# Top-k threshold search on VectorE: the interval's middle kept in scaled units, compared inside a two-input count

### Which function is being tuned?

```python
top_k = min(TOPK_MAX, S // 4)                       # 256
logits = jnp.einsum('bthd,bsd->bths', qib.astype(jnp.float32), k_idx_f)
iscore = jnp.einsum('bth,bths->bts', wib.astype(jnp.float32), jax.nn.relu(logits))
iscore = jnp.where(causal[None], iscore, NEG)
_, sel = lax.top_k(iscore, top_k)
...
y_att = dsa_sparse_attention(q, k, v, q_i, k_i, w_i) * jax.nn.silu(g_att)
y_conv = conformer_conv(u_glu, w_dw[l], b_dw[l], g_cnorm[l], b_cnorm[l], w_pw2[l], b_pw2[l]) * jax.nn.silu(g_conv)
y = jnp.concatenate([y_att, y_conv], axis=-1) @ w_out[l]
x = x + gate[:, None, :] * rmsnorm(y, g_post[l])
```

### What was edited?

The search keeps `middle`, the interval's middle divided by 2^(bit+1), so that it starts at 0.5. A round first computes `doubled` = 2 * middle - 0.5 (or - 1.0 at bit 0), which is not waited for; the count becomes a `scalar_tensor_tensor` that multiplies each digit by 2^-(bit+1) and compares it with `middle`, read as a tensor of stride 0 along the row; and one step, (cnt >= wanted) + doubled, gives the next middle. The rounds at which VectorE does its other work are renumbered.

```diff
--- before.py
+++ after.py
@@ -43,9 +43,9 @@
 QUARTER = 2 * P
 PRODS = 4
 
-U_ROUND = {1: 0, 3: 1, 5: 2, 8: 3}
+U_ROUND = {1: 0, 4: 1, 7: 2, 10: 3}
 Q_ROUND = {15: 0, 16: 1}
-CONV_ROUND = 20
+CONV_ROUND = 23
 GC_ROUND = 29
 
 GA_AFTER = {1: (0,), 3: range(1, 5), 5: (5,), 7: (6,), 13: (7,)}
@@ -194,7 +194,7 @@
         ms, rstd, pw8 = scratch(TB), scratch(TB), scratch(TB)
         kb, kib, wi, qb = scratch(1), scratch(1), scratch(NI), scratch(NI)
         cand, cnt, drop, wanted, sign, theta, signs, limit = (scratch(1) for _ in range(8))
-        found, step_up, tiny = (scratch(1) for _ in range(3))
+        found, doubled, tiny, middle = (scratch(1) for _ in range(4))
         mx, nb = scratch(2), scratch(2)
         pick = scratch(NI)
         denom, rden = scratch(NH), scratch(NH)
@@ -1237,7 +1237,7 @@
             halves_of = xs[:].bitcast(U16)
             rounds = [0]
 
-            def count(digit, at_least):
+            def between_counts():
 
                 r = rounds[0]
                 if r in U_ROUND:
@@ -1248,26 +1248,27 @@
                     conv_sum()
                 if r == GC_ROUND:
                     conv_gate()
-                link(V.tensor_scalar(tie[:], digit, at_least, None, ALU.is_ge, ALU.add, accum_out=cnt))
-
-            count(xs[:], 0.0)
+
+            between_counts()
+            link(V.tensor_scalar(tie[:], xs[:], 0.0, None, ALU.is_ge, ALU.add, accum_out=cnt))
             link(V.tensor_scalar(sign, cnt, float(TOPK), 2.0, ALU.is_ge, ALU.mult))
             link(V.tensor_scalar(sign, sign, -1.0, None, ALU.add))
             V.tensor_scalar(upper[:], xs[:].bitcast(BF16)[:, 1::2], sign, 0.0, ALU.mult, ALU.add)
-            V.memset(cand, float(1 << 14))
+            V.memset(middle, 0.5)
 
             link(V.tensor_scalar(wanted, sign, TOPK - (T + 1) / 2, (T + 1) / 2, ALU.mult, ALU.add))
 
             def search_bit(digit, bit, out):
 
                 rounds[0] += 1
-                count(digit, cand)
-                link(V.tensor_scalar(step_up, cnt, wanted, float(1 << bit), ALU.is_ge, ALU.mult))
-                back = (1 << bit) / 2 if bit else 1
-                link(V.tensor_scalar(out, cand, step_up, float(-back), ALU.add, ALU.add))
+                between_counts()
+                V.tensor_scalar(doubled, middle, 2.0, -0.5 if bit else -1.0, ALU.mult, ALU.add)
+                link(V.scalar_tensor_tensor(out=tie[:], in0=digit, scalar=0.5 ** (bit + 1),
+                                            in1=middle.broadcast_to([P, T]), op0=ALU.mult, op1=ALU.is_ge, accum_out=cnt))
+                link(V.tensor_scalar(out, cnt, wanted, doubled, ALU.is_ge, ALU.add))
 
             for bit in range(14, -1, -1):
-                search_bit(upper_int, bit, cand)
+                search_bit(upper_int, bit, middle if bit else cand)
             link(V.tensor_scalar(tie[:], upper_int, cand, None, ALU.is_gt, ALU.add, accum_out=cnt))
             V.scalar_tensor_tensor(out=lower[:], in0=upper_int, scalar=cand, in1=halves_of[:, 0::2],
                                    op0=ALU.is_equal, op1=ALU.mult)
@@ -1275,13 +1276,13 @@
             V.tensor_scalar(tiny, cand, 128.0, 2.0 * T, ALU.is_lt, ALU.mult)
             link(V.tensor_tensor(wanted, wanted, cnt, ALU.subtract))
             link(V.tensor_tensor(wanted, wanted, tiny, ALU.add))
-            V.memset(cand, float(1 << 15))
+            V.memset(middle, 0.5)
             link(V.scalar_tensor_tensor(out=found, in0=found, scalar=float(np.finfo(np.float32).tiny), in1=found, op0=ALU.is_ge,
                                         op1=ALU.mult))
             link(V.tensor_tensor(found, found, sign, ALU.mult))
             lower_bits = drop.bitcast(I32)
             for bit in range(15, -1, -1):
-                search_bit(lower[:], bit, cand if bit else lower_bits)
+                search_bit(lower[:], bit, middle if bit else lower_bits)
 
             V.tensor_tensor(theta.bitcast(I32), lower_bits, found.bitcast(I32), ALU.bitwise_or).then_inc(s_theta, 1)
             dve.wait_ge(s_theta, 1)
```

### What did one profiled run look like?

The page is one execution under the profiler, slowest core; times in us unless marked ns, Lnnn a source line. Parts: engine busy times, 40 slices in busy tenths (PEclk is TensorE's granted clock), DMA queues, the critical chain, the costliest instruction groups (busy, mean ns, idle before and its releaser), DMA issues.

```text
span 188.9 us, 3241 instructions; the slowest of 8 cores (182.6 to 188.9 us)
## 1 busy us (share of the span) xinstructions
PE 166.1 (88%) x1196; PEld 134.3 (71%) x1196; DVE 125.3 (66%) x271; ACT 93.1 (49%) x208; POOL 69.1 (37%) x111
## 2 busy tenths in 40 slices
PE   0179999998999799999999999899998998999850
PEld 0048888996777689999999999746567445777610
DVE  1400429485623235998999999999999998866232
ACT  3040644742543244447967962227762955774120
POOL 2999700000400102227896999021876600000010
PEclk9999999986589859888899999999999999999995
DMA  6999999999999999991099943800000085000003
GB/s 128 273 325 305 338 329 318 374 329 335 357 330 354 335 357 323 350 341 55 3 258 252 313 180 111 338 0 2 0 0 3 0 312 243 0 3 0 0 0 113
DMA packets 6351, 37.72 MB, mean 200 GB/s; under 512 B 704, under 2 KB 832, under 8 KB 3904
## 3 DMA queue, kind: packets, MB, share of 16 engines
q1 hardware_dynamic: 6336, 37.52, 59.4%
HBM read 36.99 MB, written 0.52 MB: 199 GB/s over the span
## 4 chain that ended last, share of the span: by engine, by line
PE 48%; DVE 37%; ACT 4%; DMA 4%; issue 3%; DVEq 0%; POOLq 0%; POOL 0%; SPq 0%; ACTq 0%
DVE tie L1251 18%; PE psum L460 11%; PE psum L575 8%; PE psum L437 6%; DMA scale_w<-w_scale 4%; PE psum L786 4%; DVE small L1267 3%; DVE small L1265 3%; PE psum L776 3%; PE psum L755 3%; PE psum L518 2%; PE psum L452 2%; ACT sc L1033 2%; DVE sc L1313 2%; PE psum L627 2%
## 5 line engine op out<-in xcount | busy, mean ns | idle before, releaser
L460 PE MATMUL psum<-kvp,xt 128*128 128x192 f32 x128 | 25.2, 355 | 1.0 <-ACT kvp L835 1.0
L1407 POOL TENSOR_TENSOR yp<-yp,prod 128x256 f32<-128x256 f32 x32 | 24.1, 754 | 4.8 <-ACT prod L923 2.6
L460 PEld LDWEIGHTS psum<-kvp,xt 128*128 128x128 f32 x128 | 22.9, 207 | 2.6 <-ACT kvp L835 1.4
L575 PEld LDWEIGHTS psum<-h,ag_w 128*128 128x128 f32 x128 | 20.8, 219 | 0.4
L923 ACT ACTIVATE prod<-u,colt 128x128 f32<-128x128 f32 x64 | 20.1, 392 | 1.8 <-POOL yp L1407 1.1
L575 PE MATMUL psum<-h,ag_w 128*128 128x158 f32 x128 | 21.0, 332 | 0.0
L1251 DVE TENSOR_SCALAR_CACHE_REDUCE tie<-lower,small 128x1024 f16<-128x1024 uint16 x16 | 20.5, 1278 | 0.5
L1251 DVE TENSOR_SCALAR_CACHE_REDUCE tie<-upper,small 128x1024 f16<-128x1024 int16 x15 | 19.2, 1278 | 0.4
L1117 DVE TENSOR_TENSOR sqacc<-sqacc,sq 128x1024 f32<-128x1024 f32 x7 | 8.7, 1240 | 9.2 <-ACT sq L842 9.0
L1033 ACT ACTIVATE sc<-sc,small 128x1024 f32<-128x1024 f32 x8 | 9.2, 1149 | 7.8 <-DVE small L1315 7.7
L437 PE MATMUL psum<-scale_w,c_pad 128*32 128x256 f32 x64 | 5.1, 447 | 8.8 <-DMA scale_w<-w_scale 8.8
(11 more groups left out here) (210 smaller groups left out, 362.7 us busy)
## 6 DMA issues: line engine op xcount, KB each, us to landing
scale_w<-w_scale SPq DMA_DIRECT2D x4, 1024.0 KB, 15.1
xt<-x_t SPq DMA_DIRECT2D x8, 512.0 KB, 19.4
shift_w<-w_shift SPq DMA_DIRECT2D x4, 1024.0 KB, 25.7
ag_w<-w_ag SPq DMA_DIRECT2D x4, 1024.0 KB, 23.8
gate_w<-w_gate SPq DMA_DIRECT2D x8, 512.0 KB, 9.3
wo<-w_out SPq DMA_DIRECT2D x2, 2048.0 KB, 8.6
q_w<-w_q SPq DMA_DIRECT2D x1, 2048.0 KB, 28.6
gc_w<-w_gc SPq DMA_DIRECT2D x1, 2048.0 KB, 18.3
```

Source lines behind the costliest of these rows:

```text
L460: last = nc.tensor.matmul(psum[:, b // 2, (b % 2) * KV:(b % 2 + 1) * KV], xt[:, j, b * P:(b + 1) * P], kvp[:, j % 2, :], start=(j == 0 and ...
L575: ins = nc.tensor.matmul(psum[:, AG_BANK[b], 0:EXT], ag_w[:, b, k, :], h[:, k, :], start=(k == 0), stop=(k == KC - 1))
L1407: add = G.tensor_tensor(yp[:, cs, :], yp[:, cs, :], part, ALU.add)
```

### How long did it take before?

| what | value |
|---|---|
| median of 3 runs | 189.73 us (189.19 to 189.82) |
| the profiled execution's own time | 190.68 us |
| its span on the slowest core (cores: 182.6 to 188.9) | 188.9 us |
| PE busy | 166.1 us (88%) |
| DVE (VectorE) busy | 125.3 us (66%), 271 instructions |
| ACT (ScalarE) busy | 93.1 us (49%) |
| POOL (GpSimd) busy | 69.1 us (37%) |
| chain that ended last | PE 48%, DVE 37%, ACT 4%, DMA 4%, issue 3% |

### What was expected?

VectorE's back-to-back counts to the search's end at 145.05 were taken as the bound. Undisturbed 5.3 us gained, but turns with GpSimd put `conv_sum` near 139 and the search's end near 157, 12 later: 201 us, range 192 to 208.

### Did it help?

The edit cost 7.0% of the run time.

The kernel got slower: 202.92 us median (202.37 to 203.33, 4 runs) against 189.56 us (189.19 to 189.82, 4 runs), a ratio of 1.070 (95% interval 1.065 to 1.075). The forecast was 201 us, 192 to 208.

The account below looks back on a forecast made before the run.

Parts of the forecast that it names:

- exclusive turns: VectorE's two-SBUF-input counts beside GpSimd's tap sums: one engine's instruction ends before the other's starts, one 754 ns addition per round.
- what one dependent step less is worth: VectorE's 31 search rounds, undisturbed: one 0.25 us step fewer, less 0.07 for doubling and 0.01 for the count, 5.3 us gained.
- the round beside an addition: A VectorE search round while GpSimd adds: about 1.93 us against 1.82 before, letting through one addition, about 0.65 of it work.
- when `conv_sum` comes: Some 23 of GpSimd's 36 instructions done near 128; the other 13 x 0.86 = 11 put it near 139 instead of 121.57.
- what follows: Behind the search's end near 157, 12 later: scores queued behind the convolution's mean may add a little, idle waits absorb some.
- The strongest way to the other side: In the counts, the one-column stride-0 operand takes no turn from GpSimd: 5.3 us gained, end near 184.5; chance of faster 0.09.

### Why was the prediction right, and where its sum was not?

**The main cause.** The kernel took 202.92 us instead of 189.56. The new count reads both its inputs from SBUF, and such an instruction of VectorE and an addition of GpSimd take turns. The count kept GpSimd's additions of the convolution's taps back: 1196 ns each instead of 754, and the sum of the convolution's two parts, `conv_sum`, which VectorE makes when they are done, began 54.7 us after the search's first count (the sign count) instead of 44.7. TensorE's work on the convolution waits for that sum, and the loss of clock and time behind it is told below. With the same algebra, the same two-input count and the same round numbers, but the one-column operand in PSUM, the additions took 755 ns, the sum came at 45.5, and the end at 113.4 to 114.1 us after the sign count, where the kernel before has 111.2 to 112.2 and the change 123.7 to 127.8. With that count alone put into the kernel before, the additions took 1164 ns and the end was at 126.1 to 127.5. By the Trainium skill, "SBUF — State Buffer", section "Who interferes with whom", a VectorE instruction with two SBUF inputs contends with a GpSimd instruction that reads SBUF, and one with at most one SBUF input outside the two-port modes doesn't; 1196 against 755 ns agrees with both halves.

**Foreseen: exclusive turns, read from three rows.** The kernel before already had two-input instructions beside the additions: 1.80 us for a full-width one, 0.55 for a one-column subtraction whose neighbour took 0.16. The prediction read both as waits for a turn and said that the counts would bring turns in every round. The turns came; but it was GpSimd that waited. The traces bear out the reading of the full-width instruction: in that same execution it took 1.28 or 1.29 us on five of the eight cores and 1.63 to 1.80 on the other three. They don't test that of the subtraction, which took 0.55 to 0.57 on every core of every kernel, always beside additions.

**Foreseen: what one dependent step less is worth.** 5.3 us over 31 rounds was forecast. With the operand in PSUM the search ended 61.5 us after the sign count instead of 67.2 to 68.2, so 5.7 to 6.7. The two-input count is even shorter than the old one, 1210 against 1278 ns. For the rounds behind `conv_sum` the forecast took 1.62 us, where its own terms give 1.82 - 0.17 = 1.65; undisturbed rounds took 1.64, and the slip is worth 0.3 us.

**Mis-sized: the round beside an addition.** 1.93 us was taken, with the count waiting for some 0.65 of an addition's 0.75, a share that no row gave. Measured: 1.67. Between one count's end and the next one's start lie 0.42 us (accumulator read, one step, doubling), and the waiting addition let the next count start after them with only 0.03 us of delay (1235 to 1250 ns instead of 1210). So VectorE lost next to nothing in a round, GpSimd lost its pace: one addition in 1.67 us instead of 0.80.

**Mis-sized with it: when `conv_sum` comes.** It was forecast 62 us after the sign count (139 in the times of the profile before) and came at 54.7. Nineteen rounds shorter by 0.26 are 4.9 of that. The rest is VectorE's standing still: 11 us were forecast, all at `conv_sum`; it was 2.80 there and 5.59 at the query's copy, 8.4 in all. That copy was not thought of: ScalarE makes it behind products whose buffers GpSimd frees, and while VectorE stood there GpSimd added at 0.80 us each. The search's end, forecast 12 us later, came 5.8 later.

**Missed in the other direction: what follows.** The forecast had the end move with the search's end and said the scores behind the convolution's mean "may add a little". They were the path: the search's end was 5.8 us later, the end of the span 15.7 (both from the sign count, slowest core). TensorE, idle for 13.41 us ahead of the convolution's mean, fell to a granted clock of 0.50 (1.2 GHz), and the next two groups cost 3.0 us more; GpSimd's steps on the convolution's rows took 10.4 us instead of 7.8. TensorE's product on the normalized rows began 15.5 us later, and from there on the distance stayed. VectorE's mask, now beside them and beside the output gate's rows, took 12.2 instead of 7.5; the forecast had the head maxima begin right at the search's end (145.05 in the profile before), where the mask comes first and they began at 152.30. Six us too much at the search's end and ten too little behind it partly cancelled, and the slowest core happened to begin its search 3.4 us earlier than that of before. So it is partly luck that 201 lies so near to 202.92; the terms are not as good.

**The strongest way to the other side didn't come.** An operand of one column read with a stride of 0 could have taken no turn from GpSimd. It takes one: 1196 ns for an addition with it in SBUF, 755 with it in PSUM. And if it hadn't, 184.5 us would not have followed at the change's round numbers: with the operand in PSUM TensorE still paused 4.24 us ahead of the mean, its clock fell to 0.50, and the mask took 13.4 us, so that the end lay 1.2 to 2.9 us behind the kernel before. The gain appeared only with the operand in PSUM and the round numbers of before, `conv_sum` at 20 instead of 23 and `glu` at its old rounds: no pause, a clock of 1.00, the end at 107.9 to 108.5 us, 2.7 to 4.3 sooner than before.

**What stays open.** With the operand in PSUM at the change's round numbers the mask takes 6 us more than before: 2.79 of waiting for ScalarE, 3.2 in longer instructions beside GpSimd. What either would give back by itself wasn't tested by a run, and neither was `conv_sum` at round 20 without the old rounds of `glu`.

### What carries over to other kernels?

Before a one-input instruction is made a two-input one to save a step, look at what GpSimd does beside it. Here, with both inputs in SBUF, GpSimd got one addition for each count, 1.67 us apart, while the step saved was 0.18 us; with the one-column operand in a PSUM bank that TensorE leaves alone the saving stayed. Look for the loss on the engine that isn't touched: here VectorE's rounds got shorter while the convolution's sum came 10 us later. And when the work between steps is bound to round numbers, shorter rounds are worth a gain only if what TensorE waits for moves forward with them.

### What did the runs show of the hardware that was not expected?

- The turns are lopsided on this pair. Beside the counts an addition of 0.73 us is recorded with 1.59 us, while the count grows from 1210 to about 1240 ns; 0.42 us between two counts are enough to let one addition through. That is less than the addition's own 0.73 us: by the records the one that began at 95.30 us ended at 96.89, and the next count had begun at 96.73. The addition needs the turn for less time than its record shows.
- An instruction with one SBUF input can be held as well. The mask's first comparison (float32, a pointer scalar, no accumulator) takes 0.75 us in the kernel before, with GpSimd idle; with the operand in PSUM and the round numbers of before it took 2.88, beside a 1024-column step of GpSimd that had begun 0.05 us earlier. It ended 0.55 us after that step. ScalarE reads the same scores at that moment in both. With the two-input count alone put into the kernel before, one execution shows both: 0.75 us on the four cores where GpSimd was idle, 2.94 to 2.97 on the four where such a step began 0.03 us behind the comparison. The old count, with its accumulator, took 1278 ns whether GpSimd was adding or not. The Trainium skill, "SBUF — State Buffer", section "Who interferes with whom", lists `tensor_scalar` without an accumulator among those that can take the shared ports; 2.88 against 0.75 agrees.

VectorE's timeline of the kernel with the operand in PSUM and the round numbers of before, core 0, and then GpSimd's:

```profile
131.77 2.88 DVE L1304 TENSOR_SCALAR tie<-xs,small 128x1024 f16<-128x1024 f32 x1
```

```profile
131.72 2.38 POOL L1456 TENSOR_TENSOR gate_bc<-gate_bc,gpost 128x1024 f32<-128x1024 f32 x1
```
